# The last expert pass's rows normed by themselves and stored by index; two passes added to x by column halves

**Profiler page.** One profiled execution on the slowest core, in us unless ns is written; L12 is line 12 of the kernel. 1 busy time (PEld: TensorE's weight loads), 2 busy tenths in 40 slices (PEclk: granted clock), 3 DMA queues, 4 the chain that ended last, 5 costly groups with the idle time before them and its releaser, 6 DMA issues.

```text
span 550.2 us, 8752 instructions
## 1 busy us (share of the span) xinstructions
PE 523.5 (95%) x3196; PEld 290.1 (53%) x3196; DVE 284.3 (52%) x838; ACT 162.6 (30%) x442; POOL 99.5 (18%) x133
## 2 busy tenths in 40 slices
PE   4999999999999999999999999999989999999982
PEld 3877755648888866445555656534333333333320
DVE  2598745778676645335455555456543223212137
ACT  5422333334232221134444352203302111111223
POOL 4000003343434221100000000020122322311103
PEclk9999999999999999999999999999899999999997
DMA  8920046004004001570654020689599999998364
GB/s 300 365 72 2 0 176 246 2 1 154 0 2 153 1 2 45 206 279 22 237 184 171 1 114 1 185 310 366 170 331 364 390 382 382 371 373 315 86 200 172
DMA packets 38320, 98.10 MB, mean 178 GB/s; under 512 B 8704, under 2 KB 10931, under 8 KB 38247
## 3 DMA queue, kind: packets, MB, share of 16 engines
q1 hardware_dynamic: 30392, 78.25, 39.0%
q0 software_dynamic: 3984, 11.48, 7.9%
q10 hardware_dynamic: 3902, 7.82, 3.8%
HBM read 84.99 MB, written 16.55 MB: 185 GB/s over the span
## 4 chain that ended last, share of the span: by engine, by line
PE 93%; DVE 3%; issue 1%; ACT 1%; DMA 1%; POOL 0%; DVEq 0%; SPq 0%; ACTq 0%
PE bank L1094 15%; PE bank L663 12%; PE bank L954 10%; PE bank L1117 8%; PE bank L613 8%; PE bank L678 5%; PE bank L649 5%; PE bank L752 3%; PE bank L554 3%; PE bank L899 2%; PE bank L918 2%; PE bank L882 2%; PE bank L1076 2%; PE bank L545 2%; PE bank L976 1%; PE bank L938 1%
## 5 line engine op out<-in xcount | busy, mean ns | idle before, releaser
L1094 PE MATMUL bank<-gate_up,expert_xT 128*32 128x512 f32 x384 | 71.4, 594 | 0.6 <-issue 0.6
L663 PE MATMUL bank<-hT,weight_ring 128*128 128x288 f32 x256 | 70.5, 413 | 0.0
L1094 PE MATMUL bank<-weight_ring,expert_xT 128*32 128x512 f32 x384 | 64.3, 594 | 0.5 <-issue 0.5
L954 PE MATMUL bank<-weight_ring,mixT 128*128 128x512 f32 x128 | 60.1, 602 | 0.0
L663 PEld LDWEIGHTS bank<-hT,weight_ring 128*128 128x128 f32 x256 | 47.0, 190 | 12.0 <-issue 1.5
L1389 POOL TENSOR_TENSOR small<-small 128x1 f32<-128x1 f32 (+5 forms) x25 | 19.9, 795 | 173.4 <-DVE small L1992 173.3
L1117 PE MATMUL bank<-down,expert_hiddenT 128*32 128x512 f32 x312 | 45.4, 612 | 1.4 <-ACT expert_hiddenT L1907 1.4
L1094 PEld LDWEIGHTS bank<-weight_ring,expert_xT 128*32 128x32 f32 x384 | 16.7, 110 | 33.1 <-issue 32.1
L2585 DVE TENSOR_TENSOR expert_hidden<-bank,expert_silu 128x256 f32<-128x256 f32 x12 | 5.1, 425 | 55.5 <-ACT expert_silu L1901 55.4
L954 PEld LDWEIGHTS bank<-weight_ring,mixT 128*128 128x128 f32 x128 | 22.4, 190 | 20.6 <-issue 20.1
L1901 ACT ACTIVATE expert_silu<-bank 128x256 f32<-128x256 f32 x12 | 4.6, 384 | 94.1 <-PE bank L1094 94.1
(11 more groups left out here) (387 smaller groups left out, 900.4 us busy)
## 6 DMA issues: line engine op xcount, KB each, us to landing
down<-in_exp_w_down SPq DMA_DIRECT2D x13, 1024.0 KB, 20.0
weight_ring<-in_w_in SPq DMA_DIRECT2D x5, 2048.0 KB, 9.1
gate_up<-in_exp_w_gate SPq DMA_DIRECT2D x16, 512.0 KB, 13.1
gate_up<-in_exp_w_up SPq DMA_DIRECT2D x16, 512.0 KB, 15.3
weight_ring<-in_exp_w_gate SPq DMA_DIRECT2D x16, 512.0 KB, 13.9
weight_ring<-in_exp_w_up SPq DMA_DIRECT2D x16, 512.0 KB, 15.4
weight_ring<-in_w_out SPq DMA_DIRECT2D x2, 2048.0 KB, 8.1
down_ring<-in_exp_w_down SPq DMA_DIRECT2D x3, 1024.0 KB, 20.7
```

Source lines behind the costliest of these rows:

```text
L663: last = mm(o[:, 0:HALF], w[:, k, j * P:(j + 1) * P], hT[:, k, half], start=(k == 0), stop=(k == KD - 1))
L954: last = mm(bank[3][0:ROWS[i], 0:512], mixT[:, k, T0[i]:T0[i] + ROWS[i]], ring(G_WO0 + hf, 512)[:, k, :], start=(k == 0), stop=(k == KD - 1))
L1094: last = mm(o[t, :], xgT[:, q % 2, k, t], w[:, k], start=(k == 0), stop=(k == KD - 1))
```

**Starting point.**

| | before |
|---|---|
| median of three timed runs | 551.75 us (550.72 to 551.91) |
| profiled execution, time | 551.92 us |
| profiled execution, span | 550.2 us |
| TensorE busy | 523.5 us, 95% of the span |
| VectorE busy | 284.3 us, 52% |
| ScalarE busy | 162.6 us, 30% |
| GpSimd busy | 99.5 us, 18% |
| one-hot matmuls behind the last pass (L1206, L1210) | 531.62 to 539.74 us, 20 of them |
| granted clock of TensorE, mean | 0.991 |

**Computes.**

```python
gate = jnp.sum(jax.nn.one_hot(e_id, N_EXPERTS, dtype=F32) * w_sel[..., None], axis=-2)   # 2 of 16 experts per row
hid = jax.nn.silu(jnp.einsum('bld,edf->blef', h, w_gate)) * jnp.einsum('bld,edf->blef', h, w_up)
hid = hid * gate.astype(h.dtype)[..., None]
moe = jnp.einsum('blef,efd->bld', hid, w_down)
x = x + moe
y = x * lax.rsqrt(jnp.mean(x * x, axis=-1, keepdims=True) + EPS) * final_norm_w
```

**Change tried.** The one-hot matmuls and the adds from PSUM are gone. GpSimd fetches the rows of x that pass 11's slots belong to by an indirect DMA into `xg`, VectorE adds `ye` to them, and they are normed as a sixth tile of 128 rows, last in the order. The five tiles are normed as loaded, without pass 11, and stored; when all five stores have landed, two indirect DMAs write the sixth tile's rows over the prompt output and over the sample output. VectorE makes the index of the second from the token number. Passes 9 and 10 (`WHOLE` is 9, `PASSES` 12) are each added to x in two indirect DMAs of 512 columns; each half waits for its own half of `ye` and for the same half of the pass ahead. The tiles go in the order 0, 1, 2, 4 (64 rows), 3.

```diff
+        ENDS = [0, 1, 2, NT - 1, NT - 2]
+        A_LROW = NT
+        LAST_AT = NT
+        WHOLE = PASSES - 3
+        HALF_AT = {PASSES - 3: 29, PASSES - 2: 38}
-        def added(eng, n):
-            if n > 0:
+        def added(eng, n, halves=(0, 1)):
+            if n > WHOLE:
+                for hf in halves:
+                    eng.wait_ge(S(f"y{hf}_added"), 16 * (n - WHOLE))
+            elif n > 0:
                 eng.wait_ge(S("y_added"), 16 * n)
...
-            for i in range(NT):
-                r = ROWS[i]
-                for hf in range(2):
-                    half = y[:, hf * 512:(hf + 1) * 512]
-                    if i < NT - 1:
-                        o = fill(("end", i, hf), (2 * i + hf) % 8)
-                        done(mm(o[:, :], last_hot[:, i, :], half, start=True, stop=True), ("end", i, hf))
-                        continue
...
             added(sp, PASSES - 1)
-            for i in range(NT):
+            for i in ENDS:
                 load(x_out(i), x1_d[T0[i]:T0[i] + ROWS[i], :], f"x{i}_in")
-            for i in range(NT):
-                sp.wait_ge(S("y_normed"), i + 1)
+            for n, i in enumerate(ENDS):
+                sp.wait_ge(S("end_written"), n + 2 + (n >= LAST_AT))
                 load(y_prompt[0, T0[i]:T0[i] + P, :] if i < NT - 1 else y_sample[0], x_out(i), "y_final")
             sp.wait_ge(S("y_final"), 16 * NT)
+            for hf in range(2):
+                sp.wait_ge(S(f"y{hf}_added"), 16 * (PASSES - WHOLE))
...
+                if q >= WHOLE:
+                    for hf in range(2):
+                        added(pool, q, (hf,))
+                        drained(pool, ("ye", q, hf))
+                        at = HALF_AT[q] + hf
+                        g.indirect_dma_start(out=x1_d.rearrange("r (h c) -> (r h) c", h=2),
+                                             out_offset=bass.IndirectOffsetOnAxis(ap=ri[:, at:at + 1].bitcast(U32), axis=0),
+                                             in_=ye[:, q % YBUF, hf * 512:(hf + 1) * 512], in_offset=None,
+                                             bounds_check=2 * TOK - 1, oob_is_err=False, compute_op=ALU.add
+                                             ).then_inc(S(f"y{hf}_added"), 16)
+                    return
...
+            filled(pool, ("xgT", PASSES - 2, 1))
+            last_ids = ri[:, 16 + PASSES - 1:16 + PASSES].bitcast(U32)
+            g.indirect_dma_start(out=xg[:, 0, :], out_offset=None, in_=x1_d[0:TOK, :],
+                                 in_offset=bass.IndirectOffsetOnAxis(ap=last_ids, axis=0),
+                                 bounds_check=TOK - 1, oob_is_err=False).then_inc(S("xg0_in"), 16)
+            order = ENDS[:LAST_AT] + [A_LROW] + ENDS[LAST_AT:]
+            for n, i in enumerate(order):
+                inv_rms(A_MS + i, A_RS + i, 1, P if i == A_LROW else ROWS[i], "final_mean", n + 1, "final_rms")
+            pool.wait_ge(S("end_written"), LAST_AT + 2)
+            pool.wait_ge(S("y_final"), 16 * NT)
+            g.indirect_dma_start(out=y_prompt[0], in_=xg[:, 0, :], in_offset=None,
+                                 out_offset=bass.IndirectOffsetOnAxis(ap=last_ids, axis=0),
+                                 bounds_check=SEQ - 1, oob_is_err=False).then_inc(S("y1_added"), 16)
+            g.indirect_dma_start(out=y_sample[0], in_=xg[:, 0, :], in_offset=None,
+                                 out_offset=bass.IndirectOffsetOnAxis(ap=ri[:, 28:29].bitcast(U32), axis=0),
+                                 bounds_check=DEC - 1, oob_is_err=False).then_inc(S("y0_added"), 16)
...
+            drained(dve, ("ye", PASSES - 1, 0))
+            drained(dve, ("ye", PASSES - 1, 1))
+            dve.wait_ge(S("xg0_in"), 16 * (PASSES // 2 + 1))
+            v.tensor_tensor(xg[:, 0, :], xg[:, 0, :], ye[:, (PASSES - 1) % YBUF, :], ALU.add).then_inc(S("end_written"), 1)
             dve.wait_ge(S("norm_rows_in"), 32)
-            end_rows(0)
...
+            for n in range(NT + 2):
+                if n <= NT:
+                    i = order[n]
+                    dve.wait_ge(S("final_sq"), n + 1)
+                    mean(A_SSQ + i, A_MS + i, 1, P if i == A_LROW else ROWS[i], D, "final_mean")
+                if n >= 1:
+                    i = order[n - 1]
+                    rows, x = (P, xg[:, 0, :]) if i == A_LROW else (ROWS[i], x_out(i))
+                    dve.wait_ge(S("final_rms"), n)
+                    v.scalar_tensor_tensor(out=x, in0=x, scalar=col(A_RS + i, 1, rows), in1=wfb[0:rows, :],
+                                           op0=ALU.mult, op1=ALU.mult
+                                           ).then_inc(S("end_written"), 1)
```

More of the change, by code:

```diff
@@ L206, in encoder_layer @@
         assert e2 <= e
-        last_hot, _, last_hot_end = sb("last_rows_one_hot", [P, NT, P], at=e2)
-        assert e2 <= e
         lgt, _, e = sb("router_logits", [P, NT, NG + NE], at=e)
@@ L211, in encoder_layer @@
         before_b, _, e = sb("earlier_bf16", [P, P], BF16, at=e)
-        assert last_hot_end <= e
         trash, _, e = sb("trash_row", [P, 2], at=e)
@@ L260, in encoder_layer @@
         A_TILE, A_LAST, A_ID = 208, 216, 224
+        A_ROW = 225
         NQ = NG + 1
@@ L1194, in _ @@
             pe.nop()
-            pe.wait_ge(S("slot_one_hot"), PASSES + 1)
-            for hf in range(2):
-                drained(pe, ("ye", PASSES - 1, hf))
-            y = ye[:, (PASSES - 1) % YBUF, :]
-            for i in range(NT):
-                r = ROWS[i]
-                for hf in range(2):
-                    half = y[:, hf * 512:(hf + 1) * 512]
-                    if i < NT - 1:
-                        o = fill(("end", i, hf), (2 * i + hf) % 8)
-                        done(mm(o[:, :], last_hot[:, i, :], half, start=True, stop=True), ("end", i, hf))
-                        continue
[L1208 to L1211, removed]
         @block.sync
@@ L1469, in add_rows @@
             def add_rows(q):
+                if q >= WHOLE:
[9 more added lines that the diff above has]
+                    return
+                index = bass.IndirectOffsetOnAxis(ap=ri[:, 16 + q:17 + q].bitcast(U32), axis=0)
                 added(pool, q)
@@ L1473, in add_rows @@
                 drained(pool, ("ye", q, 1))
-                index = bass.IndirectOffsetOnAxis(ap=ri[:, 16 + q:17 + q].bitcast(U32), axis=0)
                 g.indirect_dma_start(out=x1_d, out_offset=index, in_=ye[:, q % YBUF, :], in_offset=None,
@@ L1526, in _ @@
             pool.nop()
-            for i in range(NT):
-                inv_rms(A_MS + i, A_RS + i, 1, ROWS[i], "final_mean", i + 1, "final_rms")
+            filled(pool, ("xgT", PASSES - 2, 1))
[14 more added lines that the diff above has]
+                                 bounds_check=DEC - 1, oob_is_err=False).then_inc(S("y0_added"), 16)
         @block.scalar
@@ L1966, in _ @@
             act.nop()
[L1967 to L1972, removed]
+            filled(act, ("xgT", PASSES - 1, 1))
+            for n, i in enumerate(ENDS[:LAST_AT] + [A_LROW] + ENDS[LAST_AT:]):
+                if i == A_LROW:
+                    act.wait_ge(S("end_written"), 1)
+                    rows, x = P, xg[:, 0, :]
+                else:
+                    act.wait_ge(S(f"x{i}_in"), 48 if i < 2 else 32)
+                    rows, x = ROWS[i], x_out(i)
+                if n:
+                    act.wait_ge(S("final_sq"), n)
+                a(xg[0:rows, 1, :], x, ACT.Square, accum_out=small[0:rows, A_SSQ + i:A_SSQ + i + 1]).then_inc(S("final_sq"), 1)
             act.wait_ge(S("states_out"), 16 * (2 + 2 * HB + 4))
@@ L2510, in slot_tokens @@
                 if q == PASSES - 1:
-                    v.tensor_tensor(col(A_ID), idp[:, q % 2, 1:2], o[:, 0:1], ALU.add)
+                    link(v.tensor_tensor(col(A_ID), idp[:, q % 2, 1:2], o[:, 0:1], ALU.add))
+                    link(v.tensor_scalar(col(A_LAST), col(A_ID), float(SEQ), float(8 * P), ALU.is_lt, ALU.mult))
+                    link(v.tensor_scalar(col(A_LAST + 1), col(A_ID), float(-SEQ), None, ALU.add))
+                    v.tensor_tensor(ri[:, 28:29], col(A_LAST), col(A_LAST + 1), ALU.add)
+                if q in HALF_AT:
+                    link(v.tensor_tensor(col(A_ROW), idp[:, q % 2, 1:2], o[:, 0:1], ALU.add))
+                    for hf in range(2):
+                        v.tensor_scalar(ri[:, HALF_AT[q] + hf:HALF_AT[q] + hf + 1], col(A_ROW), 2.0, float(hf), ALU.mult, ALU.add)
                 if q >= AHEAD:
@@ L2514, in slot_tokens @@
                 free(v.tensor_tensor(ri[:, 16 + q:17 + q], idp[:, q % 2, 1:2], o[:, 0:1], ALU.add), ("ids", q))
[L2516 to L2521, removed]
             for n in range(HEADS):
@@ L2663, in _ @@
                 mark_slots(q + AHEAD + 1)
-                if q == PASSES - 2:
-                    last_rows()
                 hide(q)
@@ L2689, in _ @@
             dve.nop()
[L2692 to L2705, removed]
@@ L2707, in _ @@
-            dve.wait_ge(S("norm_rows_in"), 32)
```

(9 more changed lines are left out.)

**Predicted.** TensorE sets the pace up to the last down projection, unchanged; only the end moves. 3.0 us won before the last tile's store, 6.1 added behind its landing, 0.6 off for that landing: +2.5 on 551.75, rounded down to 554.0, range 551.3 to 556.5.

**Effect.** The kernel now needs 0.9% more time.

The changed kernel takes 556.51 us (median of four runs, 556.06 to 556.70) beside 551.54 us for the kernel before (also four runs, one more than in the table ahead; 550.72 to 551.91): a ratio of 1.009, 95% interval 1.0078 to 1.0102. It is 5.0 us slower. The profiled execution took 556.46 us with a span of 554.8 us, against 550.2.

A forecast was written before the change was run, and what follows sets the result against it.

The forecast's parts named there:

- that tail: Behind the last tile's store landing: first store by index issues in about 1 us, second lands about 5 later; 6.1 us.
- it lands near 533.5: Fetch of pass 11's rows, issued at 526.5 beside 2.3 MB of loads, takes up to 7.5 us; VectorE waits for it.
- the change's gain in front of the stores: Up to the fifth tile's scaling: it ends near 543.9 against 546.9 before, so 3 us won.
- The five scalings: Norming at the end: first begins about 535.7, they follow at 1.7 us each, fifth ends near 543.9.
- The halves: Adds of passes 9 and 10: start about 2 us sooner, take nearly as long, release loads of x at 526.5, not 527.9.
- The way to the other side: Kernel end: halves land by 525.5, fetch by 531.5, store by index in 3.5 us; 550.5 us, chance of faster 0.12.
- the argument that every such transfer takes 6 us or more: Set against the faster outcome: every indirect transfer in the earlier profile rows takes 6 us or more.

**Why the prediction was wrong.**

The forecast was 554.0 us, between 551.3 and 556.5, slower with a chance of 0.73. The direction was right and the size was not: measured 556.51 us, at the very top of that range and 0.01 us outside it, a loss of 5.0 us where 2.3 were forecast.

**The main cause of the loss** is the pair of stores by index behind everything else, and the prediction named it. They start when all five tiles' stores have landed, and only when they have landed is the kernel over. With both left out, the kernel took 550.08 us instead of 556.51, 6.4 us less and 1.75 us below the kernel before. With both aimed at unused rows, so that they wait for no other store, it took 554.60. So about 1.9 us are the wait (1.6 by the rows of one execution) and 4.5 the stores: two issues of 1 us one behind the other, their transfer, and their end.

**The size of that tail was right by luck.** From the landing of the last tile's store (548.2) to the end of the span (554.8) the prediction had 6.1 us, and it was 6.6, but out of other parts. It had 1 us for the first issue and 5 for the second store to land. The second store landed 2.7 us after its issue; what filled the rest was 0.9 us from the landing of the last tile's store to the first issue and 1.6 behind the last landing, both put at nothing, and 1.35 from the first issue to the second:

```profile
DMA to landing us min/median/max: 2.7/2.7/2.7
```

That is the view of the second store's source line (L1543). The 5 us had been taken from the add of pass 10, 6.0 us from issue to landing; the 6.5 that was read for pass 9 is the distance to the next issue, and its landing took 5.8.

**The step that failed** is "it lands near 533.5", for the fetch of the last pass's rows. It landed at 536.2. Its start was foreseen within 0.6 us (527.04 against 526.5), but it took 9.2 us, and the prediction gave it 7.0, with 7.5 as the bound from earlier fetches. Those two took 7.2 and 7.7 us beside weight loads, at a DMA share of 1.02 and 1.00, so that full DMA engines alone don't explain the further 1.7 us, and that part stays open. This one was issued 0.85 us behind the first of five loads of x, 2.3 MB, and none of its packets moved for the first 4 us. With the loads held back until it had landed, it took 4.18 us. As VectorE stands still for it, the first scaling began at 538.3 instead of 535.7, 2.6 us late, and all that follows moved with it.

**What that standstill costs** was not asked in the prediction, which took it as part of the change's gain in front of the stores. With VectorE's add moved behind the scaling of the third tile, the fetch lands under work: 553.55 us, 3.0 less than the changed kernel. In that kernel the tiles' own loads then held part of the work up. So the second cause of the loss is the place of one wait in an in-order queue, in front of five tiles that don't need it.

**The rest of the sum.** The five scalings were taken at 1.7 us each, 8.2 us together; they took 7.2. Before, the tiles' sums came one by one; here ScalarE was ahead, and two of the powers could be made together, so that some scalings followed each other at once (538.32 and 539.58). Late fetch +2.6, scalings -1.0, tail +0.5: that makes 2.1 us, and the span came out at 554.8 where 552.7 was forecast. Ahead of the last tile's store 1.35 us were won instead of 3.0. In turning its span into a time the prediction also rounded down by 0.25 us.

**The halves** did what was said: the loads began at 526.2 (forecast 526.5) instead of 527.9. Put back to whole adds in the changed kernel, the time rose by 2.1 us to 558.57. Alone in the kernel before, they changed nothing (551.60 beside 551.61), because there the one-hot matmuls hold VectorE until 532.5, when the load has long landed. The Trainium skill, in "DMA: Bandwidth & Descriptors", section "Anatomy of one DMA — SWDGE (gpsimd) path", fits a DMA that GpSimd issues as 2.0 us and its bytes over 436 GB/s. By that an estimate for 256 KB instead of 512 is 2.6 us instead of 3.2; the trace agrees that half the bytes save little, with 5.3 and 4.6 us from issue to landing for the second halves of passes 9 and 10 against 5.9 and 6.1 where the changed kernel adds them whole, all of them longer than the fit.

**The way to the other side** was a fetch that lands by 531.5 and a store by index that lands in 3.5 us. The second condition came true (2.7 us), against the argument that every such transfer takes 6 us or more, and didn't bring the kernel ahead, as 0.9 us in front of the two stores and 1.6 behind them had not been counted. The first didn't: alone on the queues the fetch lands in 4.2 us, but holding the loads back for it cost more than it gave, 557.72 us in one run.

The sizes found one by one need not add up, since each was taken out of the same kernel: 6.4 us for the stores, 3.0 for the standstill, less 2.1 for the halves, leave 7.3, and the loss was 5.0. That the difference of 2.3 us is the gain from the one-hot matmuls and the adds from PSUM is worked out so, and was not run by itself.

**What to carry to other kernels.**

Work that is moved off a busy engine at the very end of a kernel is paid for in what then comes last: here 8.1 us of matmuls went, and a store that must follow all others cost 6.4. Ask of a wait in an in-order queue which of the instructions behind it need it; moved behind the third of five tiles, one such wait gave 3.0 us back. A transfer that starts sooner is worth something only if somebody waits for it: the same halves were worth 2.1 us in one kernel and nothing in the other.

**What the runs showed of the hardware.**

A fetch by index of 128 rows that GpSimd issues 0.85 us after the first of five plain loads of 2.3 MB in all doesn't share with them from its start: 9.2 us against 4.2 by itself, with the first packets 4.4 us after the issue against 1.7.

With stores by index at the end, the span goes on for about 2.0 us behind the last DMA traffic (2.2 and 2.0 in two other kernels that end so); with plain stores, about 0.9 (0.8 in the kernel before). The DMA share in 40 slices, of 552.8 to 553.4 us in the changed kernel and of 546.6 to 548.1 in the one without the stores by index, shows the last traffic at 552.83, where the span ends at 554.8, and at 547.16, where it ends at 548.1:

```profile
DMA  1100000000000000000000000000000000000000
```

```profile
DMA  9895959295959720000000000000000000000000
```

So about 1.1 of the stores' 4.5 us lie behind their last byte. What happens in that time no row shows, and it stays open.

Two windows of the changed kernel (window, its length, busy time of PE, PEld, DVE, ACT and POOL, granted clock, DMA share, GB/s):

```profile
552.50:553.00 0.50, 0.00 (x0) 0.00 (x0) 0.00 (x0) 0.00 (x0) 0.00 (x0) 0.50 0.05 16
553.00:553.50 0.50, 0.00 (x0) 0.00 (x0) 0.00 (x0) 0.00 (x0) 0.00 (x0) 0.50 0.00 0
```

The granted clock of 0.50, half speed (1.2 of 2.4 GHz), costs nothing here: TensorE has no work. It is 0.50 from about 533 us on, while before it was still 0.89 on the mean of 540 to 545, and that is why the mean over the span fell from 0.991 to 0.98.
